# An mLSTM and attention layer on eight cores: the order of ScalarE and VectorE around the mLSTM keys, and who makes the keys' low parts

## The diff under test

For the keys of each mLSTM head the low part is now made by VectorE (`keys_low`) and no longer by GpSimd. The product of the next head's SiLU (`k_prod`) stands behind the statistics of this head, and ScalarE makes the high part of the next keys after `divide_forward`. At the first keys ScalarE no longer waits for the split of later weights before the queries' tanh, and the copy and first tap of the second keys go ahead of the first exponentials. The scores' passes are reordered: the four matmuls that need only the high part of the keys come first, and wait only for it. `xn` waits for each of its two weight pieces just before that piece's matmuls. Eight matmuls that nobody reads stand ahead of the second gate product. The load of m_norm_g and the multiplication by it move behind the first `xn`.

```diff
--- before.py
+++ after.py
@@ -55,8 +55,6 @@
 
 
 M_FILL = ([("mk", 2)], [("mk", 3)], [("mz", 0), ("mo", 1), ("mz", 1)], [("mo", 2), ("mz", 2)])
-
-KEYS_AFTER = (("mo", 0), ("mk", 2), ("tr", 0), ("tr", 1))
 
 
 
@@ -414,7 +412,7 @@
         q_v = stage("q_v", "t0", "t1", "t2", "t3")
         qf_v = stage("qf_v", "prod", "lo")
         k_v = stage("k_v", "t1", "t2", "t3", "prod")
-        k_p = sem("k_lo")
+        k_low = sem("k_lo")
         sel_v = sem("sel_v")
         b_hi = sem("b_hi")
         b_lo = sem("b_lo")
@@ -602,15 +600,8 @@
             pool.affine_select(tri[:, 1], ones[:], pattern=[[-1, P]], compare_op=ALU.is_ge, fill=0.0, base=0,
                                channel_multiplier=1).then_inc(tri_p, 1)
 
-            def key_parts(h):
-                pool.wait_ge(k_a.sem, k_a.after("hi", h))
-                pool.tensor_tensor(kTm[:, 1], ky[:], kTm[:, 0].bitcast(F32), ALU.subtract).then_inc(k_p, 1)
-
-            heads = list(range(MH))
             for piece in BY_GPSIMD:
                 i = SPLIT_PIECES.index(piece)
-                while heads and i >= split_by(KEYS_AFTER[heads[0]]):
-                    key_parts(heads.pop(0))
                 pool.wait_ge(w_high, i + 1)
                 pool.tensor_tensor(parts_of(piece)[:, 1], load_of(piece)[0][:], parts_of(piece)[:, 0].bitcast(F32),
                                    ALU.subtract).then_inc(w_low_pool, 1)
@@ -739,6 +730,7 @@
                 elif t < KT - 1:
                     pe.wait_ge(gain_a.sem, gain_a.after("gain"))
                     keep_busy(6, 1)
+            keep_busy(8, 1)
             gate_products(1)
             query_half(0, 0)
             query_half(0, 1)
@@ -802,11 +794,16 @@
             def m_scores(h):
                 if h == 0:
                     pe.wait_ge(qf_v.sem, qf_v.after("lo"))
-                pe.wait_ge(k_p, h + 1)
+                pe.wait_ge(k_a.sem, k_a.after("hi", h))
                 pe.wait_ge(w_v.sem, w_v.after("xf", h))
                 for half in range(2):
-                    mm = product(ps[:, 4 + half, :], lambda a, k: qmT[:, a, h],
-                                 lambda b, k: kTm[:, b, half * HALF:(half + 1) * HALF], 1)
+                    for a in range(2):
+                        pe.matmul(ps[:, 4 + half, :], qmT[:, a, h], kTm[:, 0, half * HALF:(half + 1) * HALF],
+                                  start=(a == 0), stop=False)
+                pe.wait_ge(k_low, h + 1)
+                for half in range(2):
+                    mm = pe.matmul(ps[:, 4 + half, :], qmT[:, 0, h], kTm[:, 1, half * HALF:(half + 1) * HALF],
+                                   start=False, stop=True)
                 mm.then_inc(m_pe.sem, 1)
 
             def m_transposes(h):
@@ -838,10 +835,11 @@
             def weighted_x(c):
 
                 name = ("xn", c)
-                begin(name)
+                pe.wait_ge(*ring_read(RING[RING.index(name) - 2]))
                 if c == 0:
                     pe.wait_ge(ptm_v, MH)
                 for e in range(2):
+                    pe.wait_ge(*low_put(pieces_of(name)[e]))
                     mm = product(ring(name, e * HALF, HALF), lambda a, k: column_tile(name, e, a, k),
                                  lambda b, k: pTm[:, b, k, :], KT)
                 mm.then_inc(ring_done, 1)
@@ -1295,7 +1293,11 @@
                 dve.wait_ge(m_pe.sem, m_pe.after("bb", h))
                 dve.scalar_tensor_tensor(xe[:, 1], mask[:], 0.0, banks(6), ALU.max, ALU.subtract).then_inc(w_v.sem, 1)
 
-            def weigh(h, before_sum=None):
+            def keys_low(h):
+                dve.wait_ge(k_a.sem, k_a.after("hi", h))
+                low(kTm[:, 1], ky[:], kTm[:, 0]).then_inc(k_low, 1)
+
+            def weigh(h):
 
                 def step(ins):
                     ins.then_inc(w_v.sem, 1)
@@ -1319,8 +1321,8 @@
                 after("dd")
                 step(dve.reciprocal(mst[:, 1], mst[:, 1]))
                 after("rd")
-                if before_sum is not None:
-                    before_sum()
+                if h + 1 < MH:
+                    k_prod(h + 1)
                 dve.wait_ge(w_a.sem, w_a.after("pf", h))
                 step(dve.scalar_tensor_tensor(xe[:, 1], xe[:, 1], mst[:, 1, 1:2], xe[:, 0], ALU.mult, ALU.add))
 
@@ -1329,6 +1331,7 @@
                 low(pTm[:, 1, :, h * P:(h + 1) * P], ring(("tr", h), 0, S).rearrange("p (k s) -> p k s", k=KT),
                     pTm[:, 0, :, h * P:(h + 1) * P]).then_inc(ptm_v, 1)
 
+            keys_low(0)
             exponents(0)
             for h in range(MH):
                 if h + 1 < MH:
@@ -1337,23 +1340,16 @@
                     select(h + 1)
                     if h == 2:
                         gate_z(0)
-                    k_prod(h + 1)
-                if h == 2:
-                    weigh(h, lambda: gate_z(1))
-                else:
-                    weigh(h)
+                weigh(h)
                 if h + 1 < MH:
+                    keys_low(h + 1)
                     exponents(h + 1)
-                else:
-                    gate_z(2)
+                if h >= 2:
+                    gate_z(h - 1)
                 m_low(h)
             low_part(("xn", 0))
             low_part(("xn", 1))
             gate_z(MH - 1)
-
-            dve.wait_ge(mnorm_loaded, 16)
-            dve.wait_ge(gate_v.sem, gate_v.after("prod", MH - 1))
-            dve.scalar_tensor_tensor(mgate[:], mgate[:], 0.25, mnorm[:], ALU.mult, ALU.mult).then_inc(mg_v, 1)
 
             for c in range(4):
                 name = ("xn", c)
@@ -1363,6 +1359,10 @@
                 low(zT[c % 2][:, 1].rearrange("p e s -> p (e s)"), ring(name, 0, 2 * HALF),
                     zT[c % 2][:, 0].rearrange("p e s -> p (e s)")).then_inc(z_v, 1)
                 low_part(("mv", c))
+
+            dve.wait_ge(mnorm_loaded, 16)
+            dve.wait_ge(gate_v.sem, gate_v.after("prod", MH - 1))
+            dve.scalar_tensor_tensor(mgate[:], mgate[:], 0.25, mnorm[:], ALU.mult, ALU.mult).then_inc(mg_v, 1)
 
             dve.wait_ge(h_a.sem, h_a.after("rstd"))
             dve.wait_ge(mg_v, 1)
@@ -1736,7 +1736,7 @@
                 g = MH + h
                 act.wait_ge(k_a.sem, k_a.after("copied", h))
                 if h > 0:
-                    act.wait_ge(k_p, h)
+                    act.wait_ge(k_low, h)
                 else:
                     act.wait_ge(q_v.sem, q_v.after("t3"))
                 act.activation(ky[:], kin[:, 0:S], ACT.Identity, scale=prm[:, V_CW + g * CONV:V_CW + g * CONV + 1],
@@ -1782,33 +1782,31 @@
             act.dma_start(mask[:], consts[:, K_MASK:K_MASK + S]).then_inc(mask_loaded, 16)
             k_first(0)
             gate_o(0)
-            split_before(("mz", 0))
             act.activation(qe, qy, ACT.Tanh, scale=0.5).then_inc(q_a.sem, 1)
             k_tanh(0)
 
             act.wait_ge(dec_v.sem, dec_v.after("exp_arg"))
             own_exp = ocol[:, 1].rearrange("p (r x) -> p r x", r=2)[:, :, 0:MH]
             act.activation(own_exp, own_exp, ACT.Exp).then_inc(dec_a.sem, 1)
+            k_high(0)
             act.wait_ge(qf_v.sem, qf_v.after("prod"))
             high(qmT[:, 0], qy, scale=Q_SCALE).then_inc(q_a.sem, 1)
-            k_high(0)
-            split_before(("mk", 1))
-            split_before(("mo", 1))
-            exponentials(0)
             k_copy(1)
             k_first(1)
+            exponentials(0)
+            split_before(("mo", 1))
             for h in range(MH):
+                if h == 2:
+                    gate_z(0)
                 if h + 1 < MH:
                     k_tanh(h + 1)
                 if h == 2:
-                    gate_z(0)
+                    gate_o(1)
+                divide_forward(h)
                 if h + 1 < MH:
                     k_high(h + 1)
-                if h == 2:
-                    gate_o(1)
-                elif h == MH - 1:
+                else:
                     gate_o(2)
-                divide_forward(h)
                 if h >= 2:
                     gate_z(h - 1)
                 split_before(M_FILL[h][-1])
@@ -1820,12 +1818,10 @@
                 high(pTm[:, 0, :, h * P:(h + 1) * P], ring(("tr", h), 0, S).rearrange("p (k s) -> p k s", k=KT)) \
                     .then_inc(ptm_a, 1)
                 if h + 1 < MH:
-                    exponentials(h + 1)
                     if h + 2 < MH:
                         k_first(h + 2)
+                    exponentials(h + 1)
                     split_before(("tr", h))
-            act.wait_ge(k_p, MH)
-            act.dma_start(mnorm[:], m_norm_g.partition_broadcast(P)).then_inc(mnorm_loaded, 16)
             gate_o(MH - 1)
             gate_z(MH - 1)
             split_before(("xn", 0))
@@ -1836,6 +1832,9 @@
                 if c >= 2:
                     act.wait_ge(mv_done, c - 1)
                 high(zT[c % 2][:, 0].rearrange("p e s -> p (e s)"), ring(name, 0, 2 * HALF)).then_inc(z_a, 1)
+                if c == 0:
+                    act.wait_ge(k_low, MH)
```

(1 more changed line is left out.)

## What the kernel has to compute

```python
def _mlstm_chunkwise(q, k, v, i_pre, log_f):      # q scaled by dk**-0.5
    ...
        D = jnp.where(causal, ab[..., :, None] - ab[..., None, :] + ib[..., None, :], -jnp.inf)
        mj = jnp.maximum(inter, jnp.max(D, axis=-1))
        s = jnp.einsum('nhjd,nhsd->nhjs', qb, kb) * jnp.exp(D - mj[..., None])
        num = w_inter[..., None] * jnp.einsum('nhjd,nhde->nhje', qb, C) + jnp.einsum('nhjs,nhse->nhje', s, vb)
        den = w_inter * jnp.einsum('nhjd,nhd->nhj', qb, n) + jnp.sum(s, axis=-1)
        h = num / jnp.maximum(jnp.abs(den), jnp.exp(-mj))[..., None]
    ...
def _layer(x, ...):                               # x: 1 x 1024 x 1024, float32
    xn = _rmsnorm(x, pre_g)
    proj = xn @ w_in
    m_qk, m_v, m_g, m_o, m_z, a_q, a_k, a_v, a_z, g_merge = jnp.split(proj, cuts, axis=-1)
    m_qk = jax.nn.silu(_centred_dwconv(m_qk, conv_w, conv_b))          # width 4, per channel
    mq, mk = jnp.split(m_qk, 2, axis=-1)                               # 4 heads x 128 each
    ...
    h2 = _mlstm_chunkwise(q2, k2, v2, i2, lf2)                         # forward and flipped
    h = _rmsnorm(h2[:B] + jnp.flip(h2[B:], 2), m_norm_g)
    h_a = jax.nn.sigmoid(m_o) * h.reshape(B, S, M_WIDTH) * jax.nn.silu(m_z)
    ...
    o = _diff_attention(aq, ak, av, lam)                               # 8 heads, rotary q and k
    h_b = rmsnorm(o) * (1 - lam_init) * jax.nn.silu(a_z)
    g_a, g_b = jnp.split(jax.nn.sigmoid(g_merge + b_merge), 2, axis=-1)
    out = (g_a * (h_a @ w_branch_m) + g_b * (h_b @ w_branch_a)) @ w_out
    return x + _rmsnorm(out, post_g)
```

## The kernel as it stood

| quantity | value |
|---|---|
| time, median of 2 runs | 581.86 us (574.49 to 589.23) |
| profiled execution: time, and span of its slowest core | 572.39 us, 570.4 us |
| spans of the eight cores | 559.3 to 570.4 us |
| TensorE busy (matmuls) | 521.3 us, 91% of the span |
| VectorE, ScalarE, GpSimd busy | 252.1, 202.6, 101.4 us |
| TensorE busy in 75-100, 100-125, 125-150, 150-175 us | 17.38, 21.45, 17.67, 21.30 of 25 us |
| granted clock in the same four stretches | 0.86, 1.00, 0.86, 0.84 |
| granted clock, 175-200 us and 200-225 us | 0.96, 1.00 |
| GpSimd's low part of 128x1024 (L607) | 2,378 ns |
| VectorE's low part of 128x1024 out of SBUF (L1021, kT_a) | 1,320 ns |

### Profiler output for the unedited kernel

The page is one execution under the profiler, slowest core; times in us unless marked ns, Lnnn a source line. Parts: engine busy times, 40 slices in busy tenths (PEclk is TensorE's granted clock), DMA queues, the critical chain, the costliest instruction groups (busy, mean ns, idle before and its releaser), DMA issues.

```text
span 570.4 us, 7019 instructions; the slowest of 8 cores (559.3 to 570.4 us)
## 1 busy us (share of the span) xinstructions
PE 521.3 (91%) x2869; PEld 444.5 (78%) x2869; DVE 252.1 (44%) x412; ACT 202.6 (36%) x314; POOL 101.4 (18%) x47
## 2 busy tenths in 40 slices
PE   7979985978679999979999999999999999999996
PEld 4649874767567887868889878988888988888875
DVE  5892746777733453012133262414335143534441
ACT  4961335524333432211142234314243243414411
POOL 0032113111013243300131004004220223101000
PEclk9978997999797999999999999999999999999999
DMA  8919741004288331963460313501351013606900
GB/s 213 331 68 301 213 151 37 1 0 140 82 248 268 110 111 20 351 202 113 163 242 1 111 55 118 197 0 38 130 180 60 3 40 125 240 1 169 350 34 37
DMA packets 32831, 74.95 MB, mean 131 GB/s; under 512 B 3104, under 2 KB 16160, under 8 KB 32800
## 3 DMA queue, kind: packets, MB, share of 16 engines
q1 hardware_dynamic: 26752, 69.95, 36.8%
q10 hardware_dynamic: 6048, 4.57, 3.4%
HBM read 67.69 MB, written 4.72 MB: 127 GB/s over the span
## 4 chain that ended last, share of the span: by engine, by line
PE 68%; DVE 11%; ACT 8%; DMA 7%; issue 3%; SPq 1%; POOL 0%; ACTq 0%; DVEq 0%
PE ps L645 42%; PE ps L653 15%; DMA w_raw<-pieces 4%; DVE conv_out L1152 2%; PE ps L928 2%; DMA w_raw<-x_normed 2%; PE ps L949 2%; DVE m_weights L1311 1%; PE ps L719 1%; DMA merge_bias_a<-b_merge 1%; PE ps L702 1%; PE ps L817 1%; ACT x_split L1638 1%; PE ps L940 1%; DVE x_split L1021 1%
## 5 line engine op out<-in xcount | busy, mean ns | idle before, releaser
L615 POOL TENSOR_TENSOR w_split<-w_raw,w_split 128x1024 fp32r<-128x1024 f32 x37 | 91.2, 2472 | 364.0 <-ACT w_split L1629 364.0
L645 PE MATMUL ps<-x_split,w_split 128*128 128x512 f32 x576 | 134.9, 393 | 2.5 <-DVE g_b L1400 2.5
L645 PEld LDWEIGHTS ps<-x_split,w_split 128*128 128x128 f32 x576 | 108.0, 188 | 26.5 <-issue 4.0
L645 PE MATMUL ps<-w_split,x_split 128*128 128x256 f32 x768 | 94.1, 284 | 4.1 <-DVE v_split L1021 4.1
L645 PEld LDWEIGHTS ps<-w_split,x_split 128*128 128x128 f32 x768 | 92.6, 192 | 6.2 <-issue 6.2
L1629 ACT ACTIVATE w_split<-w_raw 128x1024 fp32r<-128x1024 f32 x48 | 49.4, 1054 | 89.1 <-DMA w_raw<-pieces 51.6
L653 PE MATMUL ps<-w_raw,x_own_f 128*128 128x256 f32 x320 | 72.5, 382 | 1.6 <-DVE m_gate L1279 1.5
L653 PEld LDWEIGHTS ps<-w_raw,x_own_f 128*128 128x128 f32 x320 | 60.6, 191 | 10.9 <-issue 2.6
L645 PE MATMUL ps<-pT_m,w_split 128*128 128x512 f32 x192 | 48.0, 412 | 3.6 <-DVE w_split L1025 3.6
L645 PEld LDWEIGHTS ps<-pT_m,w_split 128*128 128x128 f32 x192 | 37.8, 198 | 13.0 <-issue 3.9
L1021 DVE TENSOR_TENSOR v_split<-ps,v_split 128x1024 fp32r<-128x1024 f32 x8 | 9.8, 1224 | 53.9 <-ACT v_split L1638 53.9
(11 more groups left out here) (242 smaller groups left out, 648.3 us busy)
## 6 DMA issues: line engine op xcount, KB each, us to landing
w_raw<-pieces SPq DMA_DIRECT2D x84, 512.0 KB, 5.4
late_raw<-pieces SPq DMA_DIRECT2D x12, 512.0 KB, 14.6
x_tiles<-pieces SPq DMA_DIRECT2D x8, 512.0 KB, 11.5
x_normed<-x_tiles SPq DMA_DIRECT2D x8, 512.0 KB, 7.4
w_raw<-x_normed SPq DMA_DIRECT2D x8, 512.0 KB, 7.3
branch_raw<-pieces SPq DMA_DIRECT2D x8, 512.0 KB, 6.7
turn_in<-k_f ACTq DMA_DIRECT2D x16, 64.0 KB, 2.1
k_f<-turn_in ACTq DMA_DIRECT2D x16, 64.0 KB, 4.1
```

The lines of the kernel that those rows point to most:

```text
L615: pool.tensor_tensor(parts_of(piece)[:, 1], load_of(piece)[0][:], parts_of(piece)[:, 0].bitcast(F32), ALU.subtract).then_inc(w_low_pool, 1)
L645: mm = pe.matmul(dst, st(a, k), mv(b, k), start=(start and k == 0 and n == 0), stop=(stop and k == count - 1 and n == len(PASSES) - 1))
```

## Forecast, written ahead of the run

TensorE sets the end between 84 and 171 us but idles about 22 us; 18.5 us of gaps and 2 us of clock, less 1 to 2 us, take 573 to about 555 us, stated as 557 us, 549 to 569 us.

## Timing with the edit

The edit saved 4.1% of the run time.

The changed kernel takes 549.98 us (median of 11 runs, 545.78 to 564.74) against 573.18 us for the kernel before, measured beside it (median of 10). The ratio is 0.959, with a 95% interval of 0.955 to 0.963: 4.1% faster. In some executions cores show a lower granted clock for a long time and the time is some per cent longer; the ratios leave those that stand out by this out of account, the medians and ranges do not, so where the two differ, the ratio is the one to read.

The account below looks back on a forecast made before the run.

Parts of the forecast that it names:

- 18.5 us of gaps: TensorE between 84 and 171 us: 5.7 us before the first scores, 10 us before transposes, 2.8 us before weighted sums.
- 2 us of clock: A steadier granted clock on TensorE may give 2 us more; part of the stretch ran at 0.84 to 0.86.
- 1 to 2 us for late loads: Behind 171 us the gain should last to the end, less 1 to 2 us for loads that come too late.
- the product and the stall: Each head's chain ahead of the transposes loses the product (1.2 us) and a VectorE stall (1.27 to about 0.2 us).
- the earlier start: The heads' chain starts 5 us earlier, so all gaps ahead of the transposes were counted gone, 10 us.
- the first scores would start 5.7 us earlier: First scores on TensorE start near 86 instead of 91.6 us, as ScalarE's wait with a weight split goes.
- GpSimd's low part as gone from this path: At the first keys, GpSimd's 2.35 us low part, standing behind ScalarE's late tanh, goes along with ScalarE's wait.
- all gaps ahead of the transposes would go: TensorE's idle time ahead of the heads' transposes, 3.3 and 4.3 us at two groups, all counted gone: 10 us.
- the stall of the 128x2 instruction: A small VectorE instruction in each head's chain takes 1.27 us beside GpSimd's keys, about 0.2 us without.
- The eight unread matmuls, called about nothing: The eight matmuls that nobody reads were expected to give about nothing.
- the 8.8 us of the x loads as fixed: Loads of x start when a projection ends and move forward with TensorE, still 8.8 us for the second piece.
- `xn` waiting for one weight piece at a time: Ahead of the weighted sums of x, this takes 2.8 us of TensorE's 3.6 us gap.

Follow-up runs that it names:

- the nearest kernel on the same chip: The changed kernel with the keys' low parts made by GpSimd again: 549.76 us, ratio to the kernel before 0.940.
- its three near relatives on that chip: The changed kernel without the eight unread matmuls (552.12 us), with low parts by GpSimd again (549.76 us), and with the product ahead of the statistics again (555.06 us).

## Review

### Why the prediction was right

The forecast was 557 us within 549 to 569 us, from gaps of TensorE that would close; 549.98 us was measured, 1 us above the lower bound. The prediction's own terms (18.5 us of gaps, 2 us of clock, less 1 to 2 us for late loads) give about 554 us from 573 us; it rounded to 555 us and added 2 us for scatter. Direction, place and main mechanism held, the sizes did not. On the slowest core (core 3 in both profiles) the waits gave 16.2 us instead of 18.5 us, a higher clock about 11 us instead of 2 us, and what was lost later was 4.1 us instead of 1 to 2 us. These errors partly offset each other; that the time still fell inside the range owes something to that.

**The main cause.** TensorE stood idle in the mLSTM heads because VectorE and ScalarE handed work to each other in a poor order. With little more than the product of the next keys moved behind the statistics on VectorE, and the high part of those keys behind the division on ScalarE, the kernel before became 9.8 us faster (570.79 to 560.97 us, ratio 0.982, 0.978 to 0.987), and its heads took 58.25 instead of 67.87 us. With only this undone in the changed kernel, the heads took 60.29 instead of 53.93 us. In the kernel before, on core 3, VectorE's second head reads:

```profile
99.61 1.23 DVE L1157 SCALAR_TENSOR_TENSOR conv_out<-k_tanh,conv_out 128x1024 f32<-128x1024 f32 x1 [0.72 <-ACT k_tanh L1749]
...
106.32 1.29 DVE L1325 SCALAR_TENSOR_TENSOR m_weights<-m_weights,m_stats 128x1024 f32<-128x1024 f32 x1 [1.30 <-ACT m_weights L1638]
```

The product takes 1.2 us. Moved into the 1.3 us in which VectorE waits for ScalarE's division, it leaves each head's path, and the wait for the tanh ahead of it (0.72 us) with it: 1.9 us a head. In the kernel before a stall of 1.1 us in the statistics went too (below), 3 us a head. The prediction named the product and the stall, but not the wait for the tanh.

**What gave the rest in the heads.** The order gives 9.6 us of the heads' 13.9 us when it comes first and 6.4 us when it comes last. The prediction gave the remainder to the earlier start, and that was wrong: with the first keys mended alone, the gaps ahead of the transposes stayed at 3.19, 3.31 and 4.33 us. A part that it doesn't name is the first tap of the convolution, which ScalarE now makes ahead of the exponentials. The pages have VectorE's idle time ahead of the taps, first before, then changed:

```profile
L1152 DVE SCALAR_TENSOR_TENSOR conv_out<-conv_in,params_sb,conv_out 128x1024 f32<-128x1024 f32 x12 | 17.4, 1453 | 8.1 <-ACT conv_out L1742 7.8
L1150 DVE SCALAR_TENSOR_TENSOR conv_out<-conv_in,params_sb,conv_out 128x1024 f32<-128x1024 f32 x12 | 19.4, 1619 | 0.9 <-ACT conv_out L1742 0.6
```

With the order of the heads alone the first of these waits was still 3.41 us, and two heads' scores waited 1.12 us for GpSimd's low part. Neither the tap nor the new order of the scores' passes was tried alone, so how they share the last 4.3 us isn't shown.

**The first keys.** The prediction said that the first scores would start 5.7 us earlier, once ScalarE no longer waits for a weight split. On the median core the time from the triangle products to the first scores fell from 35.89 to 30.20 us, and to 30.21 us when that one line was removed alone. The size is right to 0.1 us, half of the reason is not. The prediction also counted GpSimd's low part as gone from this path. With only the line on ScalarE removed and that low part still there, the scores began just as early, after a wait of 1.93 us for it; in the changed kernel they wait 1.95 us for the exponents, which VectorE makes behind the low part that it took over. The whole 5.7 us are those of the one line on ScalarE.

**The gaps of the heads and of the weighted sum of x.** The prediction counted 10 us and 2.8 us of idle time gone. Core 3 lost 10.5 us of idle time over this whole stretch (14.6 to 4.1 us), 2.3 us less than forecast: 8.3 us in the heads and 2.2 us ahead of the weighted sum. Its sentence that all gaps ahead of the transposes would go was nearly true; what it left out is that the scores now wait 0.9 and 1.2 us for the exponents, which VectorE reaches 1.2 us later because it makes the low part first; with the low parts made by GpSimd these waits were 0 and 0.2 us on core 6.

**The low parts.** The prediction listed the stall of the 128x2 instruction, 1.27 us beside GpSimd's work against 0.17 us without, as a gain of the move to VectorE. On core 3 that instruction ended at 122.99 us (121.72 + 1.27) and GpSimd's at 122.96 us (120.57 + 2.39). The stall did go, but not by the move: with GpSimd making the low parts again and all else changed, the kernel took 549.76 us and the heads 53.77 us, and the same small instruction took 0.17 us, since the new order starts GpSimd's work only behind the statistics; it took 0.17 us too with the order of the heads alone. The move can have been worth something only while the scores waited for both parts at once: with the order alone that wait for GpSimd was 1.12 us in two heads. The Trainium skill, page "SBUF — State Buffer", section "Who interferes with whom", states that a VectorE instruction with two SBUF inputs contends with a GpSimd instruction that reads SBUF, and that the ports which they share are an exclusive lock. With GpSimd making the low parts again, VectorE's low part of the queries, with two SBUF inputs, took 2.46 us instead of 0.69 us beside GpSimd's 2.39 us, and ended 0.5 us behind it: the trace agrees.

**The clock, sized too small.** The prediction gave 2 us to a steadier clock. With the same 276 matmul records between the first scores and the first weighted sum of x, TensorE was busy 65.2 us at a granted clock of 0.91 and then 59.3 us at 1.00: 5.9 us. The first 96 matmuls of the weighted sums took 25.22 and 22.73 us, 2.5 us more, and the second gate product 6.62 and 3.89 us, 2.7 us more. On core 3 that is 11.1 us where 2 us were forecast, and it is the term that took the time below the forecast of 557 us.

**The eight unread matmuls, called about nothing.** In the whole time that holds within the scatter: without them the ratio to the kernel before was 0.941, with them in the nearest kernel on the same chip 0.940. On the product behind them it does not. They cost no time (2.06 us within a gap), and the gate product took 3.88 to 3.90 us on all eight cores in each of the four profiled executions that had them, and 3.9 to 6.6 us without them. That is up to 2.7 us on a core; on the median core the time up to the triangle products was 16.43 us before, 15.82 us without them and 15.16 us with them.

**The loads.** The prediction took the 8.8 us of the x loads as fixed, and gave 2.8 us to `xn` waiting for one weight piece at a time. They became faster. The lists of transfers just ahead of the weighted sums, with count, size and median us to landing, first before, then changed:

```profile
w_raw<-x_normed SPq DMA_DIRECT2D x6, 512.0 KB, 8.3
w_raw<-pieces SPq DMA_DIRECT2D x2, 512.0 KB, 7.0
conv_out<-m_norm_g ACTq DMA_DIRECT2D x1, 512.0 KB, 8.5
```

```profile
w_raw<-x_normed SPq DMA_DIRECT2D x6, 512.0 KB, 6.2
w_raw<-pieces SPq DMA_DIRECT2D x2, 512.0 KB, 6.0
```

The 512 KB load of m_norm_g, which nobody needed yet, no longer stands among them. (These are lists of core 3.) With the order of the heads changed but that load left in place, the x loads took 8.4 us and the wait ahead of the first weighted sum was 4.3 us on the slowest core. This ties the two together; the move of the load alone was not tried. Waiting for one piece at a time is worth at most 0.9 us of the 2.2 us gained here: TensorE started at 145.93 us, and the low part of the second piece ended at 146.86 us (144.61 + 2.25). So that term was sized at three times what it can be. On the median core the whole stretch from the fourth transposes to the weighted sum only fell from 9.50 to 8.32 us.

**What was to be lost later.** The prediction took off 1 to 2 us for late loads. Core 3 lost 4.1 us of its lead behind the attention keys (339.2 and 343.3 us to the end), with the load of the merge bias at 8.1 instead of 6.7 us. The median core lost nothing (339.50 and 338.23 us), but in a second execution of the changed kernel core 3 took 344.7 us and the median core 340.06 us. Whether this is scatter or a small price of the change isn't settled.

On core 3 the parts add up to the measured lead: 3.4 us up to the triangle products (0.6 us of it already there ahead of the gate product), 5.7 us at the first keys, 10.5 us of waits and 5.9 us of clock in the heads, 2.1 us up to the attention keys, less 4.1 us behind: 23.5 us, 570.4 to 546.9 us.

### What to carry to other kernels

When two engines pass work back and forth, put an instruction that nobody waits for yet into the time in which the partner works, and not ahead of what the partner needs; here a 1.2 us product in the wrong place cost TensorE 2 to 3 us in each of three heads (6.4 and 9.6 us). Count the clock with the gaps: here closing 10.5 us of idle time came with 5.9 us more. Filling a gap that can't be closed with unread matmuls made the matmuls behind it up to 2.7 us faster on a core at no cost, though the whole time didn't show it. And look at the cores at a like clock before a part is called worthless: the mended first keys alone left the time of the slowest core as it was (ratio 1.001) and made the cores at nearly full clock 4 to 6 us faster. A move of work between engines should be priced after the order is mended, because the stall that it seemed to remove may go by the order alone.

### What the runs showed of the hardware

A gap of 2.37 us on TensorE ahead of the same 16 matmuls left the granted clock high on some cores and not on others, in one execution: they took 3.9 us on three cores and 5.2 to 6.6 us on five, and in the kernel before 3.9 us on one core and 5.2 to 6.6 us on seven.

With its first keys mended alone, the kernel before showed in one execution a granted clock of 0.81 or below from 100 to 250 us on core 0, also while TensorE was never idle, and 48 matmuls of the weighted sums took 12.78 us instead of 11.4 us. 0.81 lies between the two levels of 1.2 and 2.4 GHz (0.5 and 1.0). On that chip the kernel before took 585.05 us, in two other sets of runs 573.18 and 570.79 us, while the changed kernel, or the changed kernel with GpSimd making the low parts, took 548 to 550 us in all three sets. The Trainium skill, page "TensorE: Matmul & The Clock Gate", section "Part 1: The HAM clock gate", states a limiter that takes a whole die to 13/16 of the clock once three of its cores run dense matmuls. By that rule 0.81 is the level to expect and the trace agrees with the level, but not with the die: from 150 to 225 us cores 0 and 1 were at 0.81 and cores 2 and 3 of the same die at 1.00. It came in pairs of cores. Of the 81 executions on record here 36 have cores with a mean clock below 0.95, and in all 36 both cores of a pair (0 and 1, 2 and 3, 4 and 5, 6 and 7) are below or neither is; in 23 of them a die has one pair below and the other not. And the changed kernel, with TensorE 94% busy on core 3, ran at a mean of 0.989 to 1.000 on its eight cores, and its three near relatives on that chip at 0.978 to 1.000 in the runs that their ratios count, so density alone didn't bring it on here. What does, and why it struck the kernels that kept their gaps in the heads, stays open.
